# Order of projection pieces and the slot's own products in odd slots of a schedule on TensorE

**Trace summary.** How to read it: one execution, slowest core, us unless ns; L and a number is a source line. 1 busy time by engine, 2 the same in 40 slices (tenths; PEclk the granted TensorE clock), 3 DMA queues, 4 the chain that set the end, 5 groups by cost and what they waited for, 6 DMA issues and landing times. The chain is left out here.

```text
span 922.3 us, 20576 instructions; the slowest of 8 cores (903.3 to 922.3 us)
## 1 busy us (share of the span) xinstructions
PE 849.3 (92%) x8834; PEld 692.3 (75%) x8834; DVE 529.6 (57%) x1067; ACT 436.9 (47%) x673; POOL 214.6 (23%) x98
## 2 busy tenths in 40 slices
PE   2699899999999999999999999999969379899997
PEld 2578679879879878878878878856865157589986
DVE  3612584684674765467468468355011485578886
ACT  5435464454355355356355346344110234377775
POOL 0323625324414513511811811600000200100000
PEclk9899999999999999999999999999999677878888
DMA  8332222112212212212211220363460895379994
GB/s 251 82 115 84 75 72 90 53 56 82 75 55 82 77 55 81 77 55 61 91 61 50 60 72 24 111 241 121 136 213 18 263 316 211 117 242 334 317 339 164
DMA packets 37945, 117.06 MB, mean 127 GB/s; under 512 B 4032, under 2 KB 5072, under 8 KB 37728
## 3 DMA queue, kind: packets, MB, share of 16 engines
q1 hardware_dynamic: 31504, 101.07, 33.6%
q10 hardware_dynamic: 6352, 14.69, 5.0%
HBM read 115.17 MB, written 5.82 MB: 131 GB/s over the span
## 5 line engine op out<-in xcount | busy, mean ns | idle before, releaser
L660 PE MATMUL banks<-act_hi,w_hi 128*128 128x512 f32 (+1 forms) x528 | 201.7, 382 | 6.9 <-PEq L230 6.3
L661 PE MATMUL banks<-act_lo,w_hi 128*128 128x512 f32 (+1 forms) x528 | 187.3, 355 | 0.0
L662 PE MATMUL banks<-act_hi,w_lo 128*128 128x512 f32 (+1 forms) x528 | 186.8, 354 | 0.0
L593 POOL TENSOR_TENSOR w_lo<-w_raw,w_hi 128x1024 fp32r<-128x1024 f32 x31 | 74.3, 2398 | 256.5 <-ACT w_hi L959 256.5
L660 PEld LDWEIGHTS banks<-act_hi,w_hi 128*128 128x128 f32 x528 | 100.1, 190 | 31.8 <-issue 18.1
L1732 DVE TENSOR_TENSOR tail_w_low<-tail_w_ring,tail_w_high 128x704 fp32r<-128x704 f32 (+1 forms) x102 | 101.0, 1014 | 18.4 <-ACT tail_w_high L1624 17.9
L662 PEld LDWEIGHTS banks<-act_hi,w_lo 128*128 128x128 f32 x528 | 100.3, 190 | 12.0
L661 PEld LDWEIGHTS banks<-act_lo,w_hi 128*128 128x128 f32 x528 | 100.5, 190 | 11.0 <-issue 1.9
L1624 ACT ACTIVATE tail_w_high<-tail_w_ring 128x704 fp32r<-128x704 f32 (+1 forms) x102 | 89.5, 890 | 38.4 <-PE banks L1494 30.0
L1267 DVE TENSOR_TENSOR lane_products<-a_lanes,inverse_lanes 128x126 f32<-128x126 f32 (+22 forms) x248 | 75.7, 305 | 6.6
L1269 DVE TENSOR_TENSOR inverse_lanes<-inverse_lanes,lane_products 128x126 f32<-128x126 f32 (+22 forms) x248 | 63.7, 257 | 8.5
(11 more groups left out here) (312 smaller groups left out, 1624.9 us busy)
## 6 DMA issues: line engine op xcount, KB each, us to landing
w_raw<-in_wblocks SPq DMA_DIRECT2D x59, 512.0 KB, 3.6
tail_w_ring<-in_units SPq DMA_DIRECT2D x46, 512.0 KB, 10.4
tail_w_ring<-in_ffn_units SPq DMA_DIRECT2D x64, 352.0 KB, 5.8
bias_scratch<-ext_scratch SPq DMA_DIRECT2D x8, 640.0 KB
bias<-bias_scratch ACTq DMA_DIRECT2D x8, 640.0 KB, 4.1
x_tok<-in_x_win SPq DMA_DIRECT2D x8, 512.0 KB, 12.5
w_raw<-in_mix_units SPq DMA_DIRECT2D x8, 512.0 KB, 4.5
tail_gain_rows<-in_g_rows ACTq DMA_DIRECT2D x7, 512.0 KB, 14.8
```

The lines of the kernel that those rows point to most:

```text
L593: tt(wlo[:, n % SPLITS], loaded(pool, *SPLIT_BLOCKS[n]), whi[:, n % SPLITS].bitcast(F32), ALU.subtract).then_inc(w_lo, 1)
L660: mm(to, whi[:, s, kt], e.hi[:, kt, cols], start=kt == 0, stop=False)
L661: mm(to, whi[:, s, kt], e.lo[:, kt, cols], start=False, stop=False)
L662: last = mm(to, wlo[:, s, kt], e.hi[:, kt, cols], start=False, stop=kt == KT - 1)
```

**Starting point.**

| what | value |
|---|---|
| time, median of 3 runs (lowest, highest) | 928.55 us (924.82, 934.43) |
| the profiled execution's own time; its span on the slowest core | 924.38 us; 922.3 us |
| spans of the 8 cores | 903.3 to 922.3 us |
| TensorE matmul busy | 849.3 us, 92% |
| TensorE weight load busy (overlaps matmul) | 692.3 us, 75% |
| VectorE busy | 529.6 us, 57% |
| ScalarE busy | 436.9 us, 47% |
| GpSimd busy | 214.6 us, 23% |

**Task.**

```python
h = rms_norm(x, g_pre_mix)
proj = h @ w_in                                   # one wide projection
p_rwkv, q, k, v, z_ga, z_gb = jnp.split(proj, split_at, axis=-1)
y_a = rwkv7_time_mix(p_rwkv, ...)                 # chunked delta-rule recurrence, 16 heads of 64
y_b = chunk_attention(q, k, v, rel_bias)          # softmax attention over a band, 16 heads of 64
mixed = sigmoid(z_ga) * (y_a @ w_branch_a) + sigmoid(z_gb) * (y_b @ w_branch_b)
x = x + rms_norm(mixed @ w_out, g_post_mix)
...                                               # cross-attention, then a SwiGLU mixer
```

**Modification.** In odd slots below 12 of iterations 0 to 8, `steps_at` puts the filler ahead of the slot's own products. The even slots, slots 12 to 17 and iteration 9 stay as they were. The lists of VectorE and ScalarE keep their order. No state product stands in an odd slot.

```diff
     filler = (PE_NEXT if i < PAIRS else PE_GATES if i == PAIRS else PE_LAST).get(slot, [])
     if slot > 11:
+        return filler + state + found
+    if slot % 2 and i <= PAIRS:
         return filler + state + found
     return state[:1] + found + state[1:] + filler
```

**After the run.** Change in run time: +5.2%.

The changed kernel took 979.71 us (median of 4 runs, 972.17 to 984.20) against 928.03 us for the kernel before on the same chip. The ratio is 1.052, 95% interval 1.048 to 1.057. The medians differ by 52 us, but one of the four runs of the changed kernel was a slow one, with one die at a lower clock, and by the ratio, which leaves it out, the change costs about 49 us.

What follows compares the result with a forecast made beforehand. TensorE was taken to bound the kernel where the change acts. New waits of 3.3 us in each of seven iterations and 2 us in the eighth, about 25 us, taken as 22 us, gave 950 us, range 936 to 961 us.

Steps and rivals of the forecast that it cites:

- That TensorE bounds the mixing phase and that the change opens new waits there: Mixing phase: TensorE busy 74.87 of 75 us around one iteration, about 6.5 us of waits to remove; change opens new ones.
- The way to the other side: Mixing phase: TensorE's queue absorbs the waits, earlier k and v save some: 925 us; 10% within 1%, 3% over 1% faster.
- The three waits that it named: New TensorE waits per iteration: h0 behind sc 1.5 us, TV behind avT 0.4 us, up1 behind up0 1.1 us.
- A fourth term: Heads of slots 8 and 12 (bon behind out, Y behind ak): perhaps 0.3 us more wait per iteration.
- VectorE loses about 3 us of its order per iteration, but has idle time for that: VectorE's order of work in each iteration: about 3 us lost, covered by its idle time.
- The matmuls are the same before and after: TensorE where the change acts: same matmuls before and after, busy 74.87 of 75 us at the full granted clock.

**Why the prediction was wrong.**

The prediction said slower, and that was right; it said 950 us and at most 961, and 980 us was measured. It counted 22 us of about 50. The change costs what it does because TensorE, which bounds the mixing phase, stands still for 35.5 us more in front of four products of each iteration, and runs for 17 to 21 us at half its clock besides. The prediction missed one of the four waits (11.5 us) and the clock.

**That TensorE bounds the mixing phase and that the change opens new waits there: right, and the main cause.** The change puts pairs of products that use the same PSUM place, or depend on its being read out, back to back. On core 6 TensorE stood still for 35.5 us more in front of four products. Each single wait showed in the time: with the filler first in slot 1 alone there was one wait of 1.8 us per iteration, 12.9 us in all, and the kernel took 17 us more. The way to the other side, that TensorE's queue would absorb the waits, did not happen.

**The three waits that it named: right in place, near in sum.** It gave h0, the first state product, behind the attention scores sc 1.5 us, TV behind avT 0.4 us and up1 behind up0 1.1 us; measured were 1.84, 0.30 and 1.23 us, 24 us over the iterations, for 21. With only these slots reordered (1, 3 and 5) the kernel took 947.4 us against 921.5 us, 26 us more. A fourth term, 0.3 us an iteration in front of bon and Y, hardly showed: one wait of 0.4 us in front of bon on core 6.

**"VectorE loses about 3 us of its order per iteration, but has idle time for that": this step failed.** In slot 7 VectorE now waits 2.25 us for own, which comes behind two pieces of the filler, and starts to read it 2.5 us later in the slot than before. It has no idle time to make up for that: between the read-outs of own and of kk it stood idle for 0.9 us before and not at all after, and TB has to wait for the read-out of kk, whose place it takes. It would still have been in time for TB by about half a microsecond (the read-out of kk ended at 292.4 us and less the stretch of 2.2 us told next would have ended at 290.2; TB was ready to start at 290.8). But GpSimd's half of the split of v starts 7.03 us behind the first matmul of the slot, before and after, and VectorE, being late, now works on the inverse ahead of kk when it runs. One step of 0.27 us took 2.51 us, the read-out of kk came late, and TensorE waited 1.7 us in front of TB, 11.5 us more than before in all. By the Trainium skill, page GPSIMD Engine Reference, section Specifications, GpSimd shares its SBUF interfaces with VectorE and contends with VectorE instructions that have two SBUF inputs. By that rule, the trace agrees: the step of the inverse reads two SBUF tensors and was held for 2.2 us, while in the kernel before the read-out of kk, which reads PSUM, took 1.28 us for its two halves beside the same GpSimd operation. Two runs show that in the whole change the wait comes of the two together, the lateness of own and the GpSimd operation. With the filler first in slot 7 alone, where TB stands 1.8 us closer behind kk, the wait in front of TB was 3.46 us and the kernel took 957.5 us against 921.5 us; less the stretch of 2.2 us it would have been an estimated 1.2 us, from lateness alone. With the whole change and only ScalarE's and GpSimd's split of v started later (GpSimd 10.87 us behind the start of slot 7 in place of 7.03), the wait in front of TB went from 11.8 us to nothing, though own was still 2.25 us late: the read-out of kk ended 10.04 us behind the start of the slot in place of 12.27, and TB was ready at 10.6. The time did not follow (967.9 us against 921.5 us): VectorE's list ended as late as before, TensorE waited at slots 12 and 13 instead, and it spent 35 us at half the clock in place of 18. So VectorE has too little room left in slots 7 to 12, and the GpSimd operation decides where that shows.

**"The matmuls are the same before and after": the work is, its speed is not.** No term of the sum stood for TensorE's clock. Behind some of the waits of 1.7 to 1.8 us the granted clock fell to its half level, with TensorE fully busy: 17 to 21 us of it on every core between 80 and 670 us of the profile, an estimated 9 us lost if half of it is, against none on seven of eight cores before. TensorE's busy time from the first product over sc to the end of the last output product grew by 7 us (median of the cores). By the Trainium skill, page TensorE: Matmul & The Clock Gate, section What's actually happening, a hardware block sets how many clock pulses reach the array by how busy TensorE has been lately. By that rule, the trace agrees: the falls stand right behind waits, as where TensorE was busy for 3.29 of 5 us and the next 5 us had a mean clock of 0.66.

Together the two losses are 44 us of the mixing phase, whose end moved by 44 us (711.0 to 755.1 us, median of the cores). In a repeat on another chip it moved by 47 us and the kernel was slower by 47.5 us (967.3 against 919.8). The other 5 us of the first comparison lie behind the mixing (199.6 to 205 us in the profile) and did not repeat, so they are not put down to the change.

**What to carry to other kernels.**

Where one engine is full and the others read its results out, long independent work belongs between two dependent products, not in front of both: here 2.8 us of filler hid waits of 0.3 to 1.8 us, and its place was worth 5% of the kernel. When a product is moved later, follow the in-order lists of the engines that read it, and look at what other engines do at the times to which these lists slide. The costliest slot was the one in which VectorE's list slid by 2.5 us into a GpSimd operation that had stayed in its place: alone it cost 36 us, and putting it back in the changed kernel gave 19 us. Budget more than the waits of a full TensorE themselves: in these runs the time grew by 8 to 52% more than the new waits on core 6.

**What the runs showed that was not expected.**

The clock's share differs much between kernels with similar waits. Slot 7 alone had 24 us of wait and a mean of 28 us at half the clock in the mixing phase; the whole change had 35.5 us of new wait and 18 us at half; slots 1, 3 and 5 had 24 us of wait and 11.5 us. A single wait of 3.46 us per iteration seems worse than several of 0.3 to 1.8 us, but slot 1 alone, with one of 1.84 us, had 17.5 us at half. With the v split started later, waits of only 0.8 us drew falls too. What decides which waits draw a fall was not tried and stays open. Half of the time at half the clock is also a rough price: TensorE's busy time from the first product over sc to the end of the last output product (median of the cores) grew by 7 us for 18 us at half in the whole change and by 15 us for 28 us in slot 7 alone, but by 4 us for 17.5 us in slot 1 alone and not at all for 11.5 us in slots 1, 3 and 5. What offset it there is not shown.

A VectorE step of 0.27 us that started together with a GpSimd operation of 2.4 us, or just behind its start, ended with it, at 2.3 to 2.5 us; one that started late in such an operation took 1.0 us. A VectorE read from PSUM beside the same operation was not stretched.
